# Reordering the first mixed inputs and the attention's value products in a two-layer decoder step

## What was changed

At the start, five constants are loaded by ScalarE's queue and one by SyncE's, and the LoRA weights and shift rows go to ScalarE's queue behind the two squares. The last two of the four modulation groups land in XM buffers 2 and 3 instead of 0 and 1. The mixes go to other buffers in another order, TensorE forms the gate's projection (e = 3) ahead of those of r and k in each half, and the LoRA products stand behind all of them. In the attention loop the value products of a step stand at its end instead of in the next step, and VectorE gates a finished head ahead of the next row maximum.

```diff
--- before.py
+++ after.py
@@ -270,6 +270,8 @@
         s_mask = sem("masks_loaded")
         s_x = [sem("x_loaded0"), sem("x_loaded1")]
         s_ada = [sem(f"ada_group_loaded{i}") for i in range(ADA_FIRST)]
+        s_sqa = sem("square_sums_by_dve")
+        s_g0 = sem("first_gate_product")
         s_adl = [sem("ada_group_between_pairs0"), sem("ada_group_between_pairs1")]
         s_a0 = sem("input_scale_ready")
         s_bz = sem("ada_banks_cleared")
@@ -422,12 +424,12 @@
 
         NSTEP = TT * H
         FIRST = (0, 2, 1, 3)
-        adaw = [ring[:, 0, :], ring[:, 1, :]] + [XM[:, i, :, :].rearrange("p k n -> p (k n)")[:, 0:4096] for i in (0, 1)]
-        MIXED = ((4, 2), (5, 3), (0, 0), (1, 1), (3, 3), (2, 2))
+        adaw = [ring[:, 0, :], ring[:, 1, :]] + [XM[:, i, :, :].rearrange("p k n -> p (k n)")[:, 0:4096] for i in (2, 3)]
+        MIXED = (((4, 0), (5, 1), (3, 3), (2, 2), (0, 0), (1, 1)), ((4, 0), (5, 1), (3, 3), (0, 0), (1, 1), (2, 2)))
 
         def mixed(mu, k):
 
-            order = [m for m, _ in MIXED]
+            order = [m for m, _ in MIXED[k // 4]]
             return 4 * (len(order) * (k // 4) + order.index(mu)) + k % 4 + 1
         PARTS = (slice(0, 3 * P), slice(3 * P, N))
 
@@ -463,15 +465,10 @@
 
         @block.sync
         def _(sp):
-            for name, dst in (("ones", ones[:, :]), ("cT", cT[:, :, :]), ("sel", sel[:, :]), ("vecs", vecs[:, :, :]),
-                              ("adab", adab[:, :]), ("ident", ident[:, :])):
-                sp.dma_start(dst, d[name]).then_inc(s_const, 16)
+            sp.dma_start(ones[:, :], d["ones"]).then_inc(s_const, 16)
             for i in range(2):
                 sp.dma_start(R0[:, 4 * i:4 * i + 4, :], d["xT"][:, 4 * i:4 * i + 4, :]).then_inc(s_x[i], 16)
             for i, g in enumerate(FIRST):
-                if i == 2:
-                    sp.dma_start(shin, d["shiftT"]).then_inc(s_l1, 16)
-                    sp.dma_start(lora1, d["lora1"]).then_inc(s_l1, 16)
                 sp.dma_start(adaw[i], d["ada"][g]).then_inc(s_ada[i], 16)
 
             def pair_weights(m):
@@ -547,11 +544,16 @@
         def _(act):
             then, mark = counter(act, s_act)
             A = nc.scalar.activation
+            for name, dst in (("cT", cT[:, :, :]), ("sel", sel[:, :]), ("vecs", vecs[:, :, :]), ("adab", adab[:, :]),
+                              ("ident", ident[:, :])):
+                act.dma_start(dst, d[name]).then_inc(s_const, 16)
             nc.scalar.preload_act_table_set("natural_log_exp_and_others")
 
             for i in range(2):
                 act.wait_ge(s_x[i], 16)
                 mark(A(R2[:, 4 * i:4 * i + 4, :], R0[:, 4 * i:4 * i + 4, :], ACT.Square), s_sq)
+            act.dma_start(lora1, d["lora1"]).then_inc(s_l1, 16)
+            act.dma_start(shin, d["shiftT"]).then_inc(s_l1, 16)
             for name, dst in (("scanm", scanm), ("maskM", maskM), ("lowm", lowm), ("lv1", lv1), ("lvm", lvm),
                               ("id64", id64)):
                 act.dma_start(dst, d[name]).then_inc(s_mask, 16)
@@ -935,7 +937,7 @@
                 ada_columns(pj[:, 1, i % 2, :], arow[i % 2]).then_inc(s_adt, 1)
 
             first_ada(0)
-            pe.wait_ge(s_sq, 3)
+            pe.wait_ge(s_sqa, 1)
             for a in range(2):
                 last = mm(bk[:, a, 0:HALF], ones[:, :], R2[:, 0, a * HALF:(a + 1) * HALF], start=True, stop=True)
             last.then_inc(s_ss, 1)
@@ -953,7 +955,7 @@
                     for a in range(2):
                         for e in range(2):
                             last = mm(bk[e * LORA:(e + 1) * LORA, 2 + a, 0:HALF], lora1[:, k, e * LORA:(e + 1) * LORA],
-                                      XM[:, 2 + e, k, a * HALF:(a + 1) * HALF], start=(k == 0), stop=(k == KT - 1))
+                                      XM[:, e, k, a * HALF:(a + 1) * HALF], start=(k == 0), stop=(k == KT - 1))
                 last.then_inc(s_hid, 1)
 
             def project(m, e, k0=0, k1=KT):
@@ -974,6 +976,8 @@
                         pe.wait_ge(s_rd, 3 * m + 1)
                     if e == 3 and m >= 1:
                         pe.wait_ge(s_ra, 7 * m + 4)
+                    if e == 3 and m == 0:
+                        pe.wait_ge(s_pw[0], 32)
                 w = ring[:, m % 2, :].rearrange("p (e k c) -> p e k c", e=4, k=KT)
                 for k in range(k0, k1):
                     if m == 0:
@@ -983,8 +987,7 @@
                         last = mm(out, w[:, e, k, :], XM[:, e, k, a * HALF:(a + 1) * HALF],
                                   start=(k == 0), stop=(k == KT - 1))
                 if k1 == KT:
-                    if m or e < 3:
-                        last.then_inc(s_pjm, 1)
+                    last.then_inc(s_pjm if m or e < 3 else s_g0, 1)
 
             def lora(m):
 
@@ -1237,11 +1240,10 @@
             pe.wait_ge(s_mask, 96)
             for half in range(2):
                 lora_hidden(half)
-                for e in (0, 1):
+                for e in (3, 0, 1):
                     project(0, e, 4 * half, 4 * half + 4)
-                if half:
-                    lora(0)
-                project(0, 3, 4 * half, 4 * half + 4)
+            lora(0)
+            pe.wait_ge(s_g0, 1)
             head_sums(0, 0)
             project(0, 2)
             chunk_products(0, 1)
@@ -1654,16 +1656,14 @@
                     pe.wait_ge(s_qpd, 64)
                 if n >= 1:
                     cache_scores(n - 1)
-                if n >= 1:
-                    row_values(n - 1)
                 if s >= 1 and g == 2:
                     turn_weights(s - 1)
                 turn_rows(n)
                 turn_cache(n)
                 if s >= 1 and g == 3:
                     decode_values(s - 1)
+                row_values(n)
             cache_scores(NSTEP - 1)
-            row_values(NSTEP - 1)
             pe.wait_ge(s_pog, H)
             part_tile(0, 0)
             part_tile(0, 1)
@@ -1780,7 +1780,7 @@
             dve.wait_ge(s_sq, 2)
             then(add_tiles(4, 6, 2))
             then(add_tiles(0, 4, 2))
-            then(add_tiles(0, 1, 1), s_sq)
+            then(add_tiles(0, 1, 1), s_sqa)
 
             def first_ada(i):
                 g = FIRST[i]
@@ -1832,22 +1832,24 @@
             modulated(0)
             normed(1)
             differences(0)
-            for i in range(2):
-                for n, (mu, dst) in enumerate(MIXED):
-                    if n == 2 and i == 0:
-                        dve.wait_ge(s_ada_mm, ADA_FIRST)
-                    if n == 4 and i == 0:
-                        first_ada(2)
-                        first_ada(3)
-                        modulated(1)
-                    if n == 4 and i == 1:
-                        dve.wait_ge(s_hida, 1)
-                        then(V.tensor_scalar(lhid[0:LORA], lhid[0:LORA], -2.0, 1.0, ALU.mult, ALU.add), s_hidr)
-                    if n == 4:
-                        dve.wait_ge(s_hid, i + 1)
-                    mix(i, mu, dst)
-                if i == 0:
-                    differences(1)
+            for n, (mu, dst) in enumerate(MIXED[0]):
+                if n == 2:
+                    dve.wait_ge(s_ada_mm, ADA_FIRST)
+                if n == 3:
+                    first_ada(2)
+                    first_ada(3)
+                    modulated(1)
+                if n == 4:
+                    dve.wait_ge(s_hid, 1)
+                mix(0, mu, dst)
+            differences(1)
+            for n, (mu, dst) in enumerate(MIXED[1]):
+                if n == 3:
+                    dve.wait_ge(s_hid, 2)
+                if n == 4:
+                    dve.wait_ge(s_hida, 1)
+                    then(V.tensor_scalar(lhid[0:LORA], lhid[0:LORA], -2.0, 1.0, ALU.mult, ALU.add), s_hidr)
+                mix(1, mu, dst)
 
             def chunk(x):
                 return x[:, 0:T].rearrange("p (c t) -> p c t", c=NCH)
@@ -2239,11 +2241,12 @@
             row_scale(0)
             for n in range(NSTEP):
                 s, g = n // TT, n % TT
+                if s >= 1 and g == 0:
+                    gate_head(s - 1)
                 if n + 1 < NSTEP:
                     row_max(n + 1)
                 if s >= 1 and g == 0:
                     decode_max(s - 1)
-                    gate_head(s - 1)
                 if n + 1 < NSTEP:
                     row_scale(n + 1)
                 cache_turned(n)
```

## What the kernel has to compute

```python
# layer 0: input, six mixes, projections r, k, v, g and the two LoRA products
shift, scale, gate = jnp.split(c @ ada_w[i] + ada_b[i], 3, axis=-1)
h = rmsnorm(x, norm_pre[i]) * (1.0 + scale[:, None, :]) + shift[:, None, :]
xx = jnp.concatenate([h_prev[:, None, :].astype(h.dtype), h[:, :-1]], axis=1) - h
xm = h[:, :, None, :] + xx[:, :, None, :] * mu
proj = jnp.einsum('btmd,mde->btme', xm[:, :, :4], w_in)
r, k, v, g = proj[:, :, 0], proj[:, :, 1], proj[:, :, 2], proj[:, :, 3]
xw, xa = xm[:, :, 4], xm[:, :, 5]
w_log = -jax.nn.softplus(-(w0 + jnp.tanh(xw @ w1) @ w2).astype(f32)) - 0.5
a = jax.nn.sigmoid((a0 + (xa @ a1) @ a2).astype(f32))
...
# layer 1: attention of the prompt and of the decode tokens
s = (jnp.einsum('bqhc,bkc->bhqk', q_lat, c_kv).astype(jnp.float32)
     + jnp.einsum('bqhr,bkr->bhqk', q_pe, k_pe).astype(jnp.float32)) * ATTN_SCALE
s = jnp.where(k_pos[None, None, None, :] <= q_pos[None, None, :, None], s, -jnp.inf)
p = jax.nn.softmax(s, axis=-1)
return jnp.einsum('bhqk,bkc->bqhc', p.astype(c_kv.dtype), c_kv)
```

## The kernel as it stood

| | |
|---|---|
| time, median of 3 runs | 1084.63 us (1080.89 to 1084.97) |
| profiled execution: time, span | 1084.63 us, 1082.8 us |
| PE busy | 1012.4 us (93%) |
| DVE, ACT, POOL busy | 485.7 us (45%), 335.3 us (31%), 92.3 us (9%) |
| chain that ended last | PE 86%, DVE 6%, ACT 3%, DMA 3%, issue 2%, SPq 1% |
| moved by DMA | 110.33 MB, mean 102 GB/s |

### One profiled run, no edit

How to read it: one execution, slowest core, us unless ns; L and a number is a source line. 1 busy time by engine, 2 the same in 40 slices (tenths; PEclk the granted TensorE clock), 3 DMA queues, 4 the chain that set the end, 5 groups by cost and what they waited for, 6 DMA issues and landing times.

```text
span 1082.8 us, 23992 instructions
## 1 busy us (share of the span) xinstructions
PE 1012.4 (93%) x10615; PEld 715.6 (66%) x10615; DVE 485.7 (45%) x927; ACT 335.3 (31%) x634; POOL 92.3 (9%) x140
## 2 busy tenths in 40 slices
PE   3889999999999999999897998999899999999996
PEld 1567767777776777777553445888684777776566
DVE  3974354544535454453555955211203454544105
ACT  2242333224233322322311325122223344543102
POOL 0011010011101001110100320000000001100111
PEclk9699999999999999999998998999899899999989
DMA  8602040220304021130422776210324222524002
GB/s 353 252 2 79 2 161 2 82 81 16 147 2 161 2 92 71 49 113 2 165 79 80 276 287 256 70 77 30 103 79 98 79 98 99 195 99 147 10 1 79
DMA packets 20135, 110.33 MB, mean 102 GB/s; under 512 B 7224, under 2 KB 11968, under 8 KB 13888
## 3 DMA queue, kind: packets, MB, share of 16 engines
q1 hardware_dynamic: 14144, 85.18, 21.0%
q0 software_dynamic: 2304, 20.97, 5.3%
q10 hardware_dynamic: 3584, 2.65, 0.8%
HBM read 102.27 MB, written 5.19 MB: 99 GB/s over the span
## 4 chain that ended last, share of the span: by engine, by line
PE 86%; DVE 6%; ACT 3%; DMA 3%; issue 2%; SPq 1%; DVEq 0%; ACTq 0%
PE pj L983 20%; PE pj L1463 7%; PE pj L1374 6%; PE pj L1514 3%; PE pj L1224 3%; PE pj L1579 3%; PE pj L1392 3%; PE bk L1094 2%; PE bk L1566 2%; PE bk L1100 2%; DMA XM<-in_ada 2%; PE bk L1494 2%; PE bk L1107 2%; PE bk L912 2%; PE pj L1598 2%; PE bk L1550 2%
## 5 line engine op out<-in xcount | busy, mean ns | idle before, releaser
L983 PE MATMUL pj<-XM,ring 128*128 128x260 f32 x992 | 253.5, 396 | 2.0 <-DVE R L1871 2.0
L983 PEld LDWEIGHTS pj<-XM,ring 128*128 128x128 f32 x992 | 178.8, 192 | 39.3 <-issue 10.4
L1463 PE MATMUL pj<-XM,ring 128*128 128x260 f32 x352 | 79.3, 388 | 2.9 <-ACT XM L797 2.9
L1463 PEld LDWEIGHTS pj<-XM,ring 128*128 128x128 f32 x352 | 67.7, 193 | 14.3 <-issue 3.8
L1931 DVE TENSOR_TENSOR arena<-arena,bk 128x512 f32<-128x512 f32 x40 | 27.5, 689 | 76.0 <-PE bk L1107 76.0
L659 ACT ACTIVATE ring<-bk 128x512 f32<-128x512 f32 x40 | 23.9, 598 | 106.6 <-PE bk L1100 106.4
L1926 DVE TENSOR_TENSOR arena<-bk,arena 128x512 f32<-128x512 f32 x40 | 27.7, 692 | 42.9 <-PE bk L1094 42.9
L1224 PE MATMUL pj<-R,ring 128*128 128x512 f32 x64 | 34.5, 655 | 5.6 <-DVE R L1983 4.2
L1904 DVE TENSOR_TENSOR ring<-bk,arena 128x512 f32<-128x512 f32 x32 | 22.1, 689 | 36.7 <-PE bk L1049 36.2
L1514 PE MATMUL pj<-arena,ring 128*128 128x260 f32 x144 | 34.8, 408 | 0.0
L1374 PE MATMUL pj<-XM,R 128*128 128x384 f32 (+1 forms) x128 | 33.7, 425 | 0.0
(11 more groups left out here) (359 smaller groups left out, 1760.6 us busy)
## 6 DMA issues: line engine op xcount, KB each, us to landing
ring<-in_ada SPq DMA_DIRECT2D x14, 2048.0 KB, 8.6
ring<-in_w_in SPq DMA_DIRECT2D x8, 2048.0 KB, 7.4
ring<-in_b_w_in SPq DMA_DIRECT2D x3, 2048.0 KB, 11.3
XM<-in_ada SPq DMA_DIRECT2D x2, 2048.0 KB, 24.0
ring<-in_w_out SPq DMA_DIRECT2D x2, 2048.0 KB, 8.1
R<-in_xT SPq DMA_DIRECT2D x2, 1040.0 KB, 6.1
R<-in_xT SPq DMA_DIRECT2D x1, 2080.0 KB, 13.4
XM<-in_Sd SPq DMA_DIRECT2D x1, 2048.0 KB, 18.5
```

What stands on the lines that cost most here:

```text
L983: last = mm(out, w[:, e, k, :], XM[:, e, k, a * HALF:(a + 1) * HALF], start=(k == 0), stop=(k == KT - 1))
L1463: last = mm(pj[:, t % 2, a, 0:HALF], w[:, k, e * P:(e + 1) * P], H1[:, k, a * HALF:(a + 1) * HALF], start=(k == 0), stop=(k == KT - 1))
```

## On the chip

Run time went up by 1.4%.

| | before | changed |
|---|---|---|
| median | 1083.62 us (1080.89 to 1084.97, 4 runs) | 1097.85 us (1095.70 to 1102.14, 4 runs) |
| ratio | | 1.014, 95% interval 1.0098 to 1.0181 |
| span of the profiled execution | 1082.8 us | 1098.4 us |

What follows compares the result with a forecast made beforehand. TensorE was taken to bound both changed stretches: the attention loop at -6.3 us and the start at about +2.0 us, together -4.3 us, so 1080.3 us, 0.4% faster, range 1075.5 to 1085.5 us.

Steps and rivals of the forecast that it cites:

- x is issued 2.35 us sooner, and what stands behind it comes forward: At the start: x issued behind one constant instead of six, so later transfers and first products come 2.35 us sooner.
- the gate's second half no longer fills the pause of TensorE ahead of project(0, 2), +3.77 us: At the start: gate products move ahead of the LoRA products and lengthen the path, 3.77 - 2.35 = +1.4 us.
- up to 1 us lost to the granted clock behind the longer pause: Behind TensorE's pause, grown to about 5 us, before project(0, 2): a lower granted clock may lose up to 1 us more.
- the loop gains 6.3 us: Attention loop: moved value products fill the 5.8 us cache-score wait; cache scores cover the 0.8 us gating wait; about -6.3 us.
- The full step of slack: Attention loop: the score chain of VectorE and ScalarE was said to keep a full step of slack.
- The strongest way to the other side: TensorE waits for the turned rows, the loop gains nothing, the start costs 3 us: 1087.5 us; chance of slower 0.06.

## Afterwards

### Why the prediction was wrong

**What made the kernel slower.** The change cost 14.2 us by the medians, where the forecast had 4.3 us faster and 1080.3 us. Three parts of it cost about 5 us each. They were measured by putting one part after another back, so each share holds for this order:

- The order of the first mixes and products. With this part alone the kernel took 1088.69 us, 5.5 us above the kernel before (1083.17 us).
- The new order of the attention loop. Added to the first part it gave 1093.74 us, 5.0 us more; in the profiles of the kernel before and the changed one the loop grew from 156.5 to 160.7 us. The loop of before took 156.3 to 157.3 us in three kernels, so the growth is clear of that spread.
- The small loads on ScalarE's queue. With them the kernel is whole: 1097.85 us, 4.1 us more by the medians, while in the profiles the value projection of head pair 0, called project(0, 2), starts 6.7 us later than with the loads back. The intervals of the two ratios to the kernel before (1.0077 to 1.0110 and 1.0098 to 1.0181) overlap a little, so this share is the least sharply measured; but the constants moved alone in the kernel before cost 6.5 us, with an interval of the ratio of 1.0043 to 1.0078.

**Step: x is issued 2.35 us sooner, and what stands behind it comes forward.** The first half was right: x was issued at 1.21 instead of 3.56 us and squared 2.1 us sooner. The rest was the wrong step. The prediction followed x and the weights and never asked when the five constants would land on their new queue: it put their landing at nothing. TensorE, VectorE and GpSimd each wait for all six constants together, so the latest sets the start. On ScalarE's queue the 64 KB of ident took 17.0 us from issue to landing instead of 2.0, and VectorE's sums of squares began at 19.68 instead of 10.73 us. When x and the weights were held back until the constants had landed, the same queue took 2.0 us for ident, so this is contention with them and not the queue itself. The Trainium skill, "DMA: Bandwidth & Descriptors", section "Queues, rings and completion order", says that each DMA engine takes turns between the queues it has work for, a packet at a time. The Trainium skill, "DMA: Bandwidth & Descriptors", section "Issuing engines are not separate DMA queues", adds that issuing from several engines saves only the time to issue. The trace agrees with the second, as what the move won was 2.35 us in the issue of x. With the first it is in line, as the small transfers landed 2.2, 5.5, 7.8, 12.3 and 17.0 us after their issue while the large ones ran; the turns themselves, and how long each took, are not shown by these runs.

**A second landing hid behind the first.** The LoRA weights and shift rows were moved ahead of the masks on ScalarE's queue, and the last mask landed near 42.7 us in the changed kernel, just ahead of 43.54 us, where TensorE first needed it. With the constants alone put back that mask landed at 45.6 us, TensorE waited 5.7 us, the attention loop started at 852.64 us (852.96 in the changed kernel), and the time was 1099.66 us. With every load put back TensorE waited 0.45 us for the masks, the loop started at 846.41 us, and the kernel took 1093.74 us. So the late masks cost nothing behind the late constants and took their place once these were early; undoing one of the two looked as if the loads did not matter.

**Step: the gate's second half no longer fills the pause of TensorE ahead of project(0, 2), +3.77 us.** Right in mechanism and size. With the new order of the first mixes and products alone project(0, 2) started at 81.58 instead of 77.93 us, +3.65 us, and TensorE's wait in front of it grew from 1.99 to 4.75 us. What failed is the 2.35 us set against it. In that kernel, with the loads as before, LoRA's first half even started near 37.9 instead of 40.74 us, and its second half still started at 57.90 us (57.76 before), because it waits for VectorE's mixes; time won ahead of that point on TensorE alone is not worth anything.

**Step: up to 1 us lost to the granted clock behind the longer pause.** The first 32 records of project(0, 2) took 8.96 us before at a granted clock of 0.81, and 8.77 us (0.83) in the changed kernel. They took 9.88 us (0.73) with the new order of the first mixes and products alone and 10.15 us (0.71) in the changed kernel with one copy on ScalarE moved. So the forecast loss came in some kernels and not in the changed one. Even the 8.96 us from which it was worked out do not come from the pause alone: behind the same 1.99 us, with the constants alone moved, the group took 7.28 us at 1.00.

What the step left out is another place. LoRA's second half came after a wait of 3.5 us in the changed kernel and took 6.44 us, against 3.73 us before. The windows of the two kernels, first the changed one, then the one before (us, PE busy, PEld, DVE, ACT, POOL, PEclk, DMA share, GB/s):

```profile
63.28:69.60 6.32, 6.32 (x32) 3.41 (x32) 4.64 (x7) 0.00 (x0) 0.00 (x0) 0.56 0.01 3
```

```profile
57.76:61.40 3.64, 3.64 (x32) 2.20 (x32) 3.64 (x6) 0.00 (x0) 0.00 (x0) 1.00 0.02 5
```

The granted clock was 0.56 in that stretch, mostly the lower level of 1.2 GHz, and 1.00 before, 2.4 GHz. It differs between kernels of much the same start: behind the same wait it was 0.68 and 5.41 us with the loads back, and 1.00 and 3.73 us with the loads and the loop back. So up to 2.7 us of such a start need not come from what was changed.

**Step: the loop gains 6.3 us.** The opposite came, +4.2 us, although both waits that were to vanish (5.8 us for the turned cache, 0.8 us for the last gating) did vanish. The sum put the wait for ScalarE's copy of the turned rows, which the value products read, at nothing. The copy is short, 0.27 us for one block, but its place counts: ScalarE does the decode exponential (0.69 us and its 0.19 us read-out) ahead of it in one step of four, and the copy of the turned decode weights (0.59 us) in another. While the value products stood in the next step this did not matter; at the end of the same step TensorE waited 14 times, 7.4 us in all. Less the two waits that vanished, TensorE's idle time in the loop grew by only 0.7 us; the other 3.5 us of the growth are longer busy time of the same 1710 records. With nothing changed but that copy moved ahead of the other two in ScalarE's step, both went: the loop took 150.4 us, with 2.76 us of idle time instead of 9.07 and 147.62 us of busy time instead of 151.65, and the kernel 1089.73 us. That the late copy is the cause of both is shown by this; how it makes the busy time longer stays open. The loop of that kernel is 6.1 us shorter than before the change, close to the forecast 6.3, so the sum would have come near for an order of ScalarE that the kernel didn't have. The full step of slack that the prediction gave the score chain did not hold for this copy, the one hand-over that the change made shorter.

**The strongest way to the other side**, the value products waiting for the turned rows and the start costing 3 us, named what happened in the loop, but gave it 1087.5 us, as it let the loop break even and left the landing of the small loads out.

### What to carry to other kernels

A load moved to another queue has to be costed by its landing beside everything else in flight, not by the issue time that it frees; loads that hold up several engines go first, ahead of the large ones. Where a consumer moves closer to its producer, look at what the producing engine has in its order ahead of it, in every variant of the step, as a 0.27 us copy behind a 0.69 us exponential is late. And if undoing one suspect changes nothing, look at which wait has taken its place before acquitting it.

### What was not expected of the hardware

A transfer of 64 KB took 2.0 us ahead of the large ones and 17.0 us as the fifth small one on ScalarE's queue beside some 10 MB on SyncE's; a mask of 32 KB took 24.5 us before and 30.1 us after the change. Meanwhile the large ones were hardly slowed: the first two modulation groups landed, by the median, after 14.5 instead of 14.1 us, and from 10 to 40 us the queues moved 416 to 433 GB/s in the changed kernel and 420 to 434 before.
